# Bidirectional SSD scan with its chunks overlapped, and no barrier between scan and attention

### Which function is being tuned?

```python
def ssd_chunked(xdt, adt, bm, cm):          # one direction; SSM_CHUNK = 128
    ...
    decay_in = jnp.exp(segsum(a))
    cb = jnp.einsum('bclgn,bcsgn->bgcls', cq, bq)
    y_diag = jnp.einsum('bgcls,bgrcls,bcsgrp->bclgrp', cb, decay_in, x)
    states = jnp.einsum('bcsgn,bgrcs,bcsgrp->bcgrpn', bq, decay_st, x)
    def step(h, inp):
        st, dcy = inp
        return dcy[..., None, None] * h + st, h
    _, prev = lax.scan(step, h0, (...))
    y_off = jnp.einsum('bclgn,bcgrpn,bgrcl->bclgrp', cq, prev, jnp.exp(a_cs))
    return (y_diag + y_off).reshape(b, s, g * r * p)
...
    y = y_f + y_b + skip.reshape(b, s, SSM_INNER)
    gated = (y * jax.nn.silu(z.astype(jnp.float32))).reshape(b, s, g, SSM_INNER // g)
    out = rmsnorm(gated, norm_w.reshape(g, SSM_INNER // g))
...
    att = diff_attention(q, k, v, lam, lam_init, subln_w[l])
    ssm = ssd_mixer(z, xbc, dt_raw, ...)
    mix = jnp.concatenate([att, ssm], axis=-1) @ w_out[l]
```

### Which lines change?

Forward loop. `Eb`, `Hfb`, `y1` and `gst` get two buffers each. `stok` of a chunk, its transposes and their copy move one round later (`dve_norm(ci - 1)`, `pe_tr(ci - 1)`, `act_ssm(ci - 1)`); the chunk state moves one round earlier, from its own round to the round before, and in PE's order behind the transposes. `pe_out` waits for `ysum` (bank 3 read) in place of `y_g`. POOL keeps `Yb` alone: both halves of `Wm` and `xdt` and the sum `y1 + y2` are DVE's, with wider instructions (`cbm` in 2 in place of 4, `Wm` in 2 of 1024 elements, `xdt` in 1 of 1024). The mean of the norm goes into ACT's Ln (scale and bias). Decay, C·B and weights of chunks 0 and 1 move into the backward loop (steps 10 to 13), and so does the first forward state. The Q column of the halo row is computed in the first rounds and stored there.

Start of attention. The barrier is gone. SP asks for q, k and v once all stores have landed, `pe_out(15)` is through (`yo_mm` 31) and the last projection is done. The transposes of the halo row run inside the first unit of attention. POOL asks for `w_out` after that copy, inside the first unit.

```diff
@@ forward loop, PE
         if ci > 0:
-            pe.wait_ge(y_g.s, y_g.at(ci - 1))
+            pe.wait_ge(ysum.s, ysum.at(ci - 1))
...
             pe_z(0)
-        for ci in range(2):
-            pe_seg(ci, 0); pe_cb(ci); pe_seg(ci, 1)
+        pe_state(15, 0)
+        pe.wait_ge(hbb_ok.s, hbb_ok.at(15))
...
             pe_z(ci + 1)
-            pe_state(15 + ci, ci)
             if ci + 2 < 16:
                 pe_seg(ci + 2, 1)
-            pe_tr(ci)
+            if ci > 0:
+                pe_tr(ci - 1)
+            if ci + 1 < 16:
+                pe_state(16 + ci, ci + 1)
@@ backward loop, PE
             pe_state(k, ci)
+            if k == 10:
+                pe_seg(0, 0); pe_cb(0); pe_seg(0, 1)
+            if k == 13:
+                pe_seg(1, 0)
+                pe_cb(1)
+                pe_seg(1, 1)
@@ chunk state and transposes share bank 7
-        if n > 15:
-            pe.wait_ge(ssm_ev.s, ssm_ev.at(n - 16))
+        if n > 16:
+            pe.wait_ge(ssm_ev.s, ssm_ev.at(n - 17))
@@ forward loop, ACT
         for ci in range(16):
-            if ci > 0:
-                act_hfb(ci)
+            for e in fsteps[ci][:1]:
+                act_ent(e)
             if ci + 2 < 16:
                 act_exp(ci + 2, 0)
-            for e in fsteps[ci][:1]:
-                act_ent(e)
             act_z(ci + 1)
+            act_hfb(ci + 1)
             if ci + 2 < 16:
                 act_exp(ci + 2, 1)
+            if ci > 0:
+                act_ssm(ci - 1)
             act_finish(ci)
@@ norm: mean inside Ln
-        act.activation(out=gst[:, 4:6], in_=gst[:, 4:6], func=AF.Ln)._wait_ge(gms.s, gms.at(ci)).then_inc(gln.s, 1)
+        act.activation(out=gst[r, 4:6], in_=gst[r, 0:2], func=AF.Ln, scale=1.0 / 256, bias=epsc[r, 0:1])._wait_ge(gsq.s, gsq.at(2 * ci + 1)).then_inc(gln.s, 1)
@@ weights, both directions on DVE
+        dve.tensor_tensor(out=xdt[:].rearrange("p d (h q) -> p d h q", q=64), in0=x3(x_tok[:, ci, :]).unsqueeze(1).to_broadcast([128, 2, 8, 64]),
+                          in1=dtw[:, :, ci, :].unsqueeze(3).to_broadcast([128, 2, 8, 64]), op=ALU.mult).then_inc(xd.s, 1)
         for g in range(2):
-            dve.tensor_tensor(out=Wm[:, 0, g * 4:(g + 1) * 4, :], in0=Eb[:, g * 4:(g + 1) * 4, :], in1=cbm[:, g, 0, :].unsqueeze(1).to_broadcast([128, 4, 128]),
-                              op=ALU.mult)._wait_ge(eb_ok.s, eb_ok.at(2 * ci + g)).then_inc(wmf.s, 1)
+            dve.wait_ge(eb_ok.s, eb_ok.at(2 * ci + g))
+            dve.tensor_tensor(out=Wm[:, :, g * 4:(g + 1) * 4, :], in0=Ebs[ci % 2][:, g * 4:(g + 1) * 4, :].unsqueeze(1).to_broadcast([128, 2, 4, 128]),
+                              in1=cbm[:, g, :, :].unsqueeze(2).to_broadcast([128, 2, 4, 128]), op=ALU.mult).then_inc(wm.s, 1)
@@ forward loop, DVE
+        dve_xw(15, 0, 0)
         for ci in range(16):
+            dve_h(15 + ci, 0, ci, Hf)
             if ci + 2 < 16:
                 dve_yf(ci + 2)
-            dve_xw(15 + ci, 0, ci)
             if ci + 1 < 16:
                 dve_w(ci + 1)
+                dve_xw(16 + ci, 0, ci + 1)
             for e in fsteps[ci][:1]:
                 dve_ent(e)
+            if ci > 0:
+                dve_norm(ci - 1)
             dve_y(ci)
-            dve_h(15 + ci, 0, ci, Hf)
-            dve_norm(ci)
@@ end of ssd
-    barrier(c)
@@ attention, SP and POOL
         for s in c.kv_done:
             sp.wait_ge(s.s, s.base)
+
+        sp.wait_ge(c.yo_mm.s, c.yo_mm.at(31))
+        sp.wait_ge(c.ssd_mm.s, c.ssd_mm.at(c.ssd_last))
...
-        wov = c.wout_d.rearrange("(kc p) n -> p kc n", p=128)
-        for q2 in range(2):
-            pool.dma_start(out=woutb[:, :, q2 * 512:(q2 + 1) * 512], in_=wov[:, :, q2 * 512:(q2 + 1) * 512]).then_inc(c.wo_in.s, 16)
+        pool.wait_ge(c.yo_mm.s, c.yo_mm.at(31))
...
+        pool.wait_ge(c.ssm_ev.s, c.ssm_ev.at(16))
         pool.memset(attT[:, :, 2048:NQ], 0.0)._wait_ge(init.s, init.at(6)).then_inc(attz.s, 1)
+        wov = c.wout_d.rearrange("(kc p) n -> p kc n", p=128)
+        for q2 in range(2):
+            pool.dma_start(out=woutb[:, :, q2 * 512:(q2 + 1) * 512], in_=wov[:, :, q2 * 512:(q2 + 1) * 512]).then_inc(c.wo_in.s, 16)
@@ attention, PE
         pe.wait_ge(init.s, init.at(6))
+        pe.wait_ge(c.y_g.s, c.y_g.at(16))
+        pe.wait_ge(c.ssm_ev.s, c.ssm_ev.at(15))
...
+            if (u, kt) == (0, 20):
+                c.halo_tr()
```

More of the change, by code:

```diff
@@ L884, in ssd @@
     Yf = m.sb("Yf", [128, 8, 128], F32); Yb = m.sb("Yb", [128, 8, 128], F32)
-    Eb = m.sb("Eb", [128, 8, 128], BF16)
+    Ebs = [m.sb(f"Eb{i}", [128, 8, 128], BF16) for i in range(2)]
     cbm = m.sb("cbm", [128, 2, 2, 128], BF16)
@@ L1075, in sp_ent @@
             return
+        if kind == "qr":
+            sp.wait_ge(qh_ok.s, qh_ok.at(1))
+            for i in range(4):
+                sp.dma_start(out=c.qh_d.rearrange("(s i r) o -> s i r o", s=8, i=4, r=16)[:, i, :, :], in_=qhst[:, i:i + 1]).then_inc(qhout.s, 16)
         if e not in st_n:
@@ L1097, in sp_prog @@
             sp_ent(e)
-        sp.wait_ge(qh_ok.s, qh_ok.at(1))
-        for i in range(4):
-            sp.dma_start(out=c.qh_d.rearrange("(s i r) o -> s i r o", s=8, i=4, r=16)[:, i, :, :], in_=qhst[:, i:i + 1]).then_inc(qhout.s, 16)
     def dve_xw(n, d, ci):
@@ L1164, in pe_out @@
         for g in range(2):
-            ins = pe.matmul(pb[4][:, g * 256:(g + 1) * 256], lhsT=CT[:, g, cs], rhs=Hfb[:, g * 256:(g + 1) * 256], start=True, stop=True)
+            ins = pe.matmul(pb[4][:, g * 256:(g + 1) * 256], lhsT=CT[:, g, cs], rhs=Hfbs[ci % 2][:, g * 256:(g + 1) * 256], start=True, stop=True)
         ins.then_inc(yo_mm.s, 1)
@@ L1207, in pe_prog @@
         for g in range(2):
-            pe.matmul(pb[4][0:1, g * 256:(g + 1) * 256], lhsT=c.CTh[:, g:g + 1], rhs=Hfb[:, g * 256:(g + 1) * 256], start=True, stop=True)
+            pe.matmul(pb[4][0:1, g * 256:(g + 1) * 256], lhsT=c.CTh[:, g:g + 1], rhs=Hfbs[0][:, g * 256:(g + 1) * 256], start=True, stop=True)
         for g in range(2):
@@ L1218, in act_exp @@
     def act_exp(ci, hg):
-        if hg == 0 and ci > 0:
-            act.wait_ge(wmf.s, wmf.at(2 * ci - 1))
-            act.wait_ge(wmb.s, wmb.at(2 * ci - 1))
-        act.activation(out=Eb[:, hg * 4:(hg + 1) * 4, :], in_=pb[0][:, :].rearrange("p (h l) -> p h l", l=128), func=AF.Exp)._wait_ge(
+        if hg == 0 and ci > 1:
+            act.wait_ge(wm.s, wm.at(2 * ci - 3))
+        act.activation(out=Ebs[ci % 2][:, hg * 4:(hg + 1) * 4, :], in_=pb[0][:, :].rearrange("p (h l) -> p h l", l=128), func=AF.Exp)._wait_ge(
             seg_mm.s, seg_mm.at(2 * ci + hg)).then_inc(eb_ok.s, 1)
@@ L1266, in act_prog, with act_halo_ssm @@
                 act_ent(e)
-        act_hfb(16)
-        for g in range(2):
-            act.wait_ge(gsq.s, gsq.at(31 + g))
-            act.activation(out=sjunk[0:1, :], in_=y1[0:1, g * 256:(g + 1) * 256], func=AF.Square, accum_out=gst[0:1, g:g + 1])._wait_ge(
-                y_g.s, y_g.at(16)).then_inc(gsq.s, 1)
-        act.activation(out=gst[0:1, 4:6], in_=gst[0:1, 4:6], func=AF.Ln)._wait_ge(gms.s, gms.at(16)).then_inc(gln.s, 1)
-        act.activation(out=gst[0:1, 4:6], in_=gst[0:1, 4:6], func=AF.Exp, scale=-0.5)._wait_ge(gln.s, gln.at(16)).then_inc(grs.s, 1)
+        act_ssm(15)
+        act_finish(16)
+    def act_halo_ssm():
         act.wait_ge(ssz.s, ssz.at(0))
```

144 lines of the change are left out of this document (77 added, 67 removed).

### Where does the old version spend its time?

The page is one execution under the profiler, slowest core; times in us unless marked ns, Lnnn a source line. Parts: engine busy times, 40 slices in busy tenths (PEclk is TensorE's granted clock), DMA queues, the critical chain, the costliest instruction groups (busy, mean ns, idle before and its releaser), DMA issues.

```text
span 1953.6 us, 26714 instructions; the slowest of 8 cores (1934.5 to 1953.6 us)
## 1 busy us (share of the span) xinstructions
PE 1711.3 (88%) x9747; PEld 749.9 (38%) x9747; DVE 976.8 (50%) x1327; ACT 1049.3 (54%) x1413; POOL 242.9 (12%) x243
## 2 busy tenths in 40 slices
...
GB/s 265 174 190 124 17 93 23 78 68 11 20 19 22 6 97 205 44 65 66 44 44 44 1 1 1 1 1 82 230 71 118 111 112 87 116 84 78 77 62 92
DMA packets 180510, 148.75 MB, mean 76 GB/s; under 512 B 112417, under 2 KB 160161, under 8 KB 179874
## 3 DMA queue, kind: packets, MB, share of 16 engines
...
q10 hardware_dynamic: 2080, 2.10, 0.4%
...
...
## 4 chain that ended last, share of the span: by engine, by line
PE 72%; DVE 10%; DMA 5%; issue 5%; ACT 4%; SPq 1%; POOL 1%; DVEq 0%; ACTq 0%; POOLq 0%
PE ps L1574 13%; PE ps L1996 8%; PE ps L1548 7%; PE ps L1977 7%; PE ps L1985 7%; PE ps L151 4%; PE ps L1580 4%; PE ps L440 4%; PE ps L1767 3%; PE ps L993 3%; DVE adas L1631 2%; PE ps L418 1%; PE ps L402 1%; DMA vA<-vs 1%; DMA qhs<-qhst 1%
## 5 line engine op out<-in xcount | busy, mean ns | idle before, releaser
L1614 ACT ACTIVATE PT<-ps 128x1024 bf16<-128x1024 f32 x512 | 501.6, 1022 | 121.8 <-PE ps L1548 103.4
L1574 PE MATMUL ps<-PT,vA 128*128 128x512 bf16 x1024 | 314.7, 387 | 13.8 <-DMA vA<-vs 7.2
L1548 PE MATMUL ps<-qT,kT 64*128 64x512 bf16 x1024 | 201.5, 391 | 21.3 <-DMA kT<-kTs 20.4
L1977 PE MATMUL ps<-h2T,wgb 128*128 128x512 bf16 (+1 forms) x880 | 163.3, 336 | 2.1 <-DVEq L65 1.2
L1985 PE MATMUL ps<-h2T,wub 128*128 128x512 bf16 x704 | 161.9, 384 | 3.7 <-DMA wub<-w_ffn_in 3.7
L1996 PE MATMUL ps<-wfob,actT 128*128 128x512 bf16 x704 | 156.6, 386 | 7.5 <-DVE actT L2047 7.5
L1548 PEld LDWEIGHTS ps<-qT,kT 64*128 64x128 bf16 x1024 | 49.2, 93 | 201.7 <-issue 201.5
L1574 PEld LDWEIGHTS ps<-PT,vA 128*128 128x128 bf16 x1024 | 59.4, 97 | 134.9 <-issue 134.9
L1977 PEld LDWEIGHTS ps<-h2T,wgb 128*128 128x128 bf16 x880 | 76.2, 97 | 91.1 <-issue 4.2
L2017 ACT ACTIVATE facc<-facc 128x1024 f32<-128x1024 f32 x44 | 46.5, 1057 | 116.5 <-DVE facc L2036 116.5
L1996 PEld LDWEIGHTS ps<-wfob,actT 128*128 128x128 bf16 x704 | 69.8, 99 | 94.3 <-issue 14.2
...
...
## 6 DMA issues: line engine op xcount, KB each, us to landing
...
```

Of the source, the lines that this page charges most:

```text
L1548: ins = pe.matmul(pb[2 * (n % 2) + sub][:, :], lhsT=kT[prt, h, kt * 128:(kt + 1) * 128], rhs=qT[prt, h, qg * 512:(qg + 1) * 512], start=Tr ...
L1574: pe.matmul(bank(sub, u)[:, :], lhsT=vA[:, kt, h * 128:(h + 1) * 128], rhs=PT[i % NPT][:, sub * 512:(sub + 1) * 512], start=kt == 0, stop= ...
L1614: act.activation(out=PT[i % NPT][:], in_=ps[:, b:b + 1024], func=AF.Exp, scale=0.125)._wait_ge(sc_ok.s, sc_ok.at(n)).then_inc(pt_ok.s, 1)
L1977: ins = pe.matmul(pb[k % 2][:, 0:r1 - r0], lhsT=wgb[wj][:, kc, :], rhs=h2T[:, kc, t0 - 1 + r0:t0 - 1 + r1], start=kc == 0, stop=kc == 7)
```

### How fast was the old version?

| | us |
|---|---|
| median of 3 runs | 1948.89 |
| lowest, highest run | 1947.37, 2112.31 |
| profiled execution, its own time | 1954.65 |
| its span (slowest core, core 3) | 1953.6 |
| spans of the 8 cores | 1934.5 to 1953.6 |

### What did the forecast say?

The prediction took an engine-to-engine chain to bound the forward loop and transfers its end. Rounds 40, prologue 10 and end 25 sum to 75 us off 1954.65: 1879.65, or 1874 for the median, range 1838 to 1910.

### Faster or slower?

The kernel now needs 4.3% less time.

The changed kernel takes 0.9572 of the time before, 95% interval [0.9499, 0.9645]; a second measurement (run e12 below) gave 0.9551 [0.9534, 0.9567]. Its profiled execution has an own time of 1863.89 us and a span of 1862.8, against 1954.65 and 1953.6. Executions in which a die's cores ran at a lower clock are left out of all times and ratios here; for e1 and e5 the two times left are given without an interval, and e8's rows are of core 0, on the die that was not slowed.

A forecast was written before the change was run, and what follows sets the result against it.

The forecast's parts named there:

- The round, 14.0: Forward loop: each round falls from 16.7 to 14.0 us, 40 us gained over 15 rounds, bounds 18 and 64.
- The chain of 12.4 to 12.7: Forward round: the remaining chain through DVE, PE and ACT closes in 12.4 us, 12.7 with second entries averaged in.
- DVE's sum of 10.7 to 12.7: Forward round: DVE's operations add up to 10.7 us, to 12.7 with up to 2.0 lost beside POOL's Yb.
- some six rounds have a second entry, 0.3 on average: Forward loop: second Q entries in some six rounds lengthen the chain by 0.3 us a round on average.
- the first rival: Forward loop: PE's clock falls in every round, rounds of 15.5 us, 53 us gained in all, 1896 us; chance 0.12.
- The prologue, 10: Stretch from the last backward state to round 0's outputs, work moved into the backward loop: 10 us gained, bounds 5 and 19.
- about 1.5 of waiting for the first `Eb`: Backward loop: waiting for the first exponential adds about 1.5 us, beside 7.5 of moved products.
- The end, 25: From round 15's outputs to the first product with v: 26 us in place of 51.3, 25 gained, bounds 14 and 30.
- The barrier itself costs nothing beyond this: Start of attention: removing the barrier gains nothing beyond the end's 25 us.
- Late loads: Start of attention: loads stay late, the end gives only 5 us, 55 gained in all, 1894 us; chance 0.08.
- no overlap: Forward loop: a missed link holds the round at 16.7 us, 35 gained in all, 1914 us; chance 0.06.
- a PE that stays at the lower level: Forward loop: PE never leaves the lower clock level, rounds of 20.8 us, 1975 us, slower; chance 0.04.

The follow-up runs named there:

- e12: The changed kernel measured again as it is, nothing altered: 1865.1 us at the median, ratio 0.9551 to the kernel before.
- e1: Changed kernel with norm, transposes and copy-out of a chunk back in the chunk's own round: 1929.5 and 1931.0 us.
- e5: Changed kernel with the halo row's Q back at the end of the list of Q entries: 1871.2 and 1878.2 us.
- e8: Changed kernel with the halo row's products and gate ahead of chunk 15's norm and transposes, and attention not waiting for the last copy-out: ratio 0.9563.
- e7: The kernel of e6 (barrier back) with w_out asked for right after the barrier, beside q, k and v: ratio 0.9673.
- e2: Changed kernel with the previous chunk's transposes ahead of the second decay product and their copy-out ahead of the second exponential: ratio 0.951.
- e3: Changed kernel with POOL's Yb 2 columns wide instead of 128 from chunk 2 on, part of the decay exponents left out: ratio 0.9521.
- e10: Changed kernel with the edits of e2 and e3 together, part of the decay exponents left out: ratio 0.9419.
- e9: Changed kernel with second Q entries' rotary steps moved behind the next state sum and Yf on DVE and the next Yb on POOL: ratio 0.9499.
- e4: Changed kernel with decay products, C·B, exponentials and weights of chunks 0 and 1 back between the two loops: ratio 0.9595.
- e6: Changed kernel with the barrier of all engines back before attention, w_out still asked for in attention: ratio 0.9604.

### Why was the prediction right, and where it was off?

*What bounds the kernel.* A chain from engine to engine in the loop and transfers at its end: e1 and e5 to e7 show both. Putting the transposes back costs 70 us of rounds, more than the 50 they had given.

*The round, 14.0.* It is 13.4. The mechanism was right, the size was a mean of two kinds that the prediction didn't separate. The chain of 12.4 to 12.7 is that of the nine short rounds (12.1), with `Wm` at 0.68 and the wait before the state at 2.2 on average and 2.5 at most. DVE's sum of 10.7 to 12.7 met it: e2, e3 and e10 show the two as a pair, each removed alone for 0.4 a round, both for 1.5. The step that failed is "some six rounds have a second entry, 0.3 on average": five long rounds lie 4.6 above the others, 1.5 a round. Ten of these 23 us are rounds 9 and 11, behind the second entries of rounds 8 and 10, where the rotary steps stand ahead of the state sum and of `Yb` (e9); what the second entries of rounds 2, 10 and 13 cost beyond their work stays open. The clock falls, but not in each round, as the first rival had it: windows laid over the rounds give 1.00 in seven of fourteen, and the lowest, 0.82 and 0.78, in the two longest. By the rule of the Trainium skill (TensorE: Matmul & The Clock Gate, HAM oscillation) the round would have been 15.5; the trace bears it out for those two and not for the seven. And the last of the 15 rounds, 13.9 before, is 7.8, which the sum left out. That 14.0 came so near is in part luck: it was the middle between a clock that falls in no round and one that falls in every round, and round 13 has 15.4 us at a clock of 1.00.

*The prologue, 10.* It gave 7.0 between the slowest cores (e4: 7.2) and 9.5 between the medians of the eight (95.3 to 85.8). The sum between the loops was right: 2.2 us in place of 3.0. The backward loop grew by 13.8 where 9 was taken, which the prediction named as a sign against it. The products are 7.5 of it, as reckoned; the step that failed is "about 1.5 of waiting for the first `Eb`". It is 4.3 on every core, and on the slowest one the clock falls after the second wait:

```profile
414.52 1.21 PE L1141 MATMUL ps<-Yf,cm 128*128 128x512 f32 x2 [3.40 <-ACT Eb L1235]
415.52 1.91 PE L1142 MATMUL ps<-Yb,cm 128*128 128x512 f32 x2
417.23 4.39 PE L986 MATMUL ps<-wB,hTw 128*128 128x512 bf16 x16
```

1.91 in place of 1.02 and 4.39 for 16 matmuls in place of some 3.6: 1.9 more with L1141, in all 13.7. On core 0 the same products after the same wait stay at the upper level:

```profile
414.80 1.10 PE L1141 MATMUL ps<-Yf,cm 128*128 128x512 f32 x2 [3.40 <-ACT Eb L1235]
```

There the stretch to the outputs of round 0 is 85.7 in place of 89.7. That the median comes so near to 10 is luck: the backward loop grew by more than was taken on every core, and 23.0 to 25.4 us lay between the loops before, where the prediction's one core had 23.0.

*The end, 25.* It gave 30, the upper bound. Four steps were off. Requests came at P+7.1, not P+10: the rotary store was issued at P+4.2 and released SP 2.9 later, where 5.4 was taken from the earlier trace rows. The landings were quicker: in e8 v is there 10.3 us after q's request, where 13 to 17.5 was reckoned. And so PE was held by the halo row's gate (P+17.9, reckoned P+15), not by k, the second sign that the prediction had named against itself; e8 moved the gate and 3.9 us came. What was reckoned of w_out holds: 7.9 us of v's landing (e7). The fourth step is "The barrier itself costs nothing beyond this": with it back, q is asked for at P+21.6 and 12 us are lost (e6). The late store of the halo row's Q costs 10 to 15 by itself (e5), and it too holds q's request, to P+21.1 on the slowest core; so the two overlap and don't add to the 30. Both together, with w_out asked for late, were not run.

*Rivals.* Late loads, no overlap and a PE that stays at the lower level are ruled out by the requests at P+7.1, the 13.37 and the clock of 0.92.

Between the slowest cores the misses were of both signs: 10 more in the rounds and 5 more at the end, 3 less in the prologue, so 12 in the sum of 75; the remaining 4 lie outside the stretches that the prediction spoke of.
